# Broadcasting the heads' running maxima with one f32r product in place of a native f32 product

## The chip, the cores and the metric

The kernel runs on one core of one Trainium2 chip, as a single launch. The metric is the device time of that launch in microseconds: the median of three runs.

## What is computed

Two layers of a hybrid trunk over 256 latent and 256 context tokens of width 1024. Each layer has a mixer (four mLSTM heads, a Fourier branch, a convolution branch, one output projection) and a channel mixer: a dense SwiGLU in layer 0, a top-2-of-8 expert SwiGLU in layer 1. The change lies in the mLSTM heads. Per head and direction the reference needs, for every pair of a query t and a key s, a stabilised decay

```
dmat = where(tril, bcum[t] - bcum[s] + ig[s], -inf)
m_t  = max(bcum[t] + m0, max over s of dmat)
s    = (q . k) * exp(dmat - m_t)
```

The kernel writes the exponent as a[s] - M[t], where a = ig - bcum and M[t] is the running maximum of a up to t. a[s] is a number per partition (the bias of an activation), M[t] is a row that must stand on all 128 partitions. That row is what the change is about. Both layers do this for 4 heads in 2 directions; layer 0 for 512 tokens, layer 1 for the 256 latent tokens alone.

## The kernel before

The order of the work is written out by hand: one program for each engine, and semaphores between them.

**Weights.** SyncE streams units of 1 MB (some of 0.5 MB) into six slots, `raw`. The load of unit n waits until unit n-6 has been used (L603). For most units ScalarE makes the rounded part `wH` (L1214) and VectorE the rest `wL` (L1641), and TensorE multiplies three times in f32r (`exact`, L649 to L651): rounded by rounded, rounded by rest, rest by rounded. The units of the modulation matrix `w_mod` are used straight from `raw` in native f32 by `mod_half_chunk` (L674), which signals the slot free itself. The weight units are numbered in the order of their use.

**Gates.** `gates` (L1716, VectorE) works on rows of 8 partitions (2 directions by 4 heads) by 512 tokens, `rowsg[0]` to `rowsg[5]`: a running sum for each direction (L1734), a = ig - sum (L1743, L1744), a running maximum of a (L1736) into `rowsg[4]` and `rowsg[5]`, and the floor -sum - M (L1748), after which it signals `gate_rows`. Each step is a `link`: VectorE waits for its own last instruction. TensorE's `gate_transposes` (L765, L766) waits for `gate_rows`, after the projections of k. In layer 0 VectorE then splits two weight units, waits in `gated` (L1761) for the sigmoid of the last `cg` projection, and runs the 31 taps of the convolution (L1774, L1777), between which more units are split. In layer 1 some taps come ahead of `gates` and the rest after it. `conv_norm` (L1785) follows the taps and waits for TensorE's `conv_mean` (L850), which stands among the projections of v or o.

**Heads.** `heads` on TensorE (L794) goes through 8 turns t = 2 * head + direction. A turn holds: `running_max(t+1)` (L808) after ScalarE's decay of turn t (`e_ready`); two half chunks of `w_mod` (L674, 8 instructions each); in odd turns the scores q.k of the next head (L802), after VectorE has weighed turn t (`p_ready`); in even turns from 2 on a wait for VectorE's `normalise` of the head before (`hs_ready`); then `read_values(t)` (L819). So the product of `running_max(1)`, (3), (5), (7) is issued in an even turn and that of (2), (4), (6) in an odd one; `running_max(0)` stands ahead of all turns. In an even turn the order is maximum, two half chunks, values; in an odd one half chunk, maximum, half chunk, scores, values.

What waits for the product: VectorE's `differences` (L1827, mask - M), then ScalarE's `decay` (L1407, L1409: the exponentials), then VectorE's `weigh` (L1839). `normalise` (L1853 to L1867) runs on VectorE between `weigh(t)` and `differences(t+1)` of even turns. In layer 1 the splits of one unit of `w_out` (ScalarE L1214, VectorE L1641) stand right after decay(0) and weigh(0); they free the slot for which the load of the sixth of the 16 `w_mod` half chunks waits.

The product itself, native f32, stationary a 0/1 column of the identity repeated 128 times, moving the 8 rows:

```python
mm(bank[3][:, lo:hi], ident[0:8, d * MH + h:d * MH + h + 1].to_broadcast([8, P]),
   rowsg[4 + d][:, lo:hi], start=True, stop=True).then_inc(mbc_mm[layer], 1)
```

Of the kernel before, what the change touches and what calls it, by code (L numbers as in the profile page):

```python
# [17 lines left out]
P = 128  # L18
# [4 lines left out]
TOK = CTX + LAT  # L23
# [4 lines left out]
MH = 4  # L28
# [69 lines left out]
def key_blocks(direction, tb):  # L98

    if direction == 0:  # L100
        return list(range(tb + 1))
    return {0: [0, 1], 1: [1], 2: [0, 1, 2, 3], 3: [0, 1, 3]}[tb]


def build(nc, x, c, ctx, c_ctx, norm1_g, norm2_g, w_mod, b_mod, w_in, b_gate, mlstm_norm_g, conv_dw, conv_db,
# [4 lines left out]
    ALU = mybir.AluOpType  # L110
# [4 lines left out]
    with es:  # L115
# [3 lines left out]
        def sem(name):  # L119
            return es.enter_context(nc.semaphore(name))  # L120

        def per_layer(name):
            return [sem(f"{name}_{layer}") for layer in range(LAYERS)]


        f32r = mybir.dt.float32r
        base = [nc.sbuf_base]

        def at_byte(name, offset, shape, dt=f32):
            return nc.alloc_sbuf_tensor_at(name, shape, dt, offset=offset)  # L130

        def put(name, shape, dt=f32):

            start = -(-base[0] // 32) * 32
            n = 4
            for d in shape[1:]:
                n *= d
            base[0] = start + n
            return at_byte(name, start, shape, dt)
# [18 lines left out]
        nitems = put("nitems", [1, 2], i32)  # L158
        scrap = put("scrap", [1, 1])
        tokc = put("tokc", [P, LTB])  # L160
        slot_tok = put("slot_tok", [P, 1], mybir.dt.uint32)
        hx_rows = nc.dram_tensor("hx_rows", (LAT, D), f32).ap()
        NOROW = 2 * NE * P
# [11 lines left out]
        ident = const[:, C_ID:C_ID + P]  # L175
# [11 lines left out]
        def u(name, at, shape, dt=f32, region=area):  # L187

            return at_byte(name, region + 4 * at, shape, dt)
# [3 lines left out]
        rows = u("rows", 0, [P, 3, P], region=h_at)  # L193
# [17 lines left out]
        condz = u("condz", 12424, [P, KT, CONDW])  # L211
        pair = u("pair", 12424 + KT * CONDW, [P, QUAD])
        rowsg = [u(f"rowsg{r}", 9352 + 512 * r, [8, TOK]) for r in range(6)]
        gates16 = u("gates16", 9352 + 4 * 512, [16, TOK])
        sigo = u("sigo", 9352, [P, NTB, MW])
        prob = u("prob", 0, [P, 2, NTB, TOK], region=h_at)
# [47 lines left out]
        def f(ap):  # L264

            return ap.bitcast(f32)

        bank = [es.enter_context(nc.psum_tensor(f"bank{i}", [P, NCOL], f32)) for i in range(8)]


        const_in = sem("const_in")
# [32 lines left out]
        gate_rows = sem("gate_rows")  # L304
# [9 lines left out]
        mbc_mm = per_layer("mbc_mm")  # L314
# [205 lines left out]
        def output_count(layer, kind, i):  # L520
            return outputs_of[layer].index((kind, i)) + 1
# [4 lines left out]
        def head_unit(layer, t, which):  # L526

            return GROUPS[layer + 1][1] - 2 * MH + t, which
# [14 lines left out]
        def cols(layer, both):  # L543

            return (0, TOK) if layer == 0 or both else (CTX, TOK)
# [97 lines left out]
        def _(pe):  # L643
            mm = nc.tensor.matmul
# [33 lines left out]
            def mod_chunk(layer, g):  # L678
                if layer == 0:
                    mod_half_chunk(g, 0)  # L680
                    mod_half_chunk(g, 1)
# [112 lines left out]
            def heads(layer):  # L794
                lo, hi = cols(layer, False)
                tbs = range(NTB) if layer == 0 else range(LTB, NTB)

                def scores(h):
                    for s in range(NTB):
                        a, z = (lo, hi) if s < 2 else (CTX, TOK)  # L800
                        o = bank[s][:, a:z] if s < 2 else bank[2][:, (s - 2) * LAT:(s - 1) * LAT]
                        last = mm(o, kT[:, h, s * P:(s + 1) * P], qT[:, h, a:z], start=True, stop=True)  # L802
                    last.then_inc(score_mm[layer], 1)

                def running_max(t):

                    h, d = divmod(t, 2)
                    mm(bank[3][:, lo:hi], ident[0:8, d * MH + h:d * MH + h + 1].to_broadcast([8, P]),  # L808
                       rowsg[4 + d][:, lo:hi], start=True, stop=True).then_inc(mbc_mm[layer], 1)

                def read_values(t):
                    h, d = divmod(t, 2)
                    for tb in tbs:
                        idx = d * NTB + tb
                        b = bank[5 + idx // 3]
                        o = b[:, (idx % 3) * 129:(idx % 3) * 129 + 129]
                        keys = key_blocks(d, tb)
                        for n, s in enumerate(keys):
                            last = mm(o, prob[:, d, s, tb * P:(tb + 1) * P], vtok[:, s, h, :],  # L819
                                      start=n == 0, stop=n == len(keys) - 1)  # L820
                    last.then_inc(out_mm[layer], 1)

                pe.wait_ge(gate_cols[layer], 2)
                pe.wait_ge(ycat_ready[layer], 4)
                pe.wait_ge(proj_ready[layer], len(outputs_of[layer]))
                scores(0)
                running_max(0)
                mod_chunk(layer, CHUNK0 + 3)

                for t in range(2 * MH):  # L830
                    if t % 2:
                        mod_half_chunk(*head_unit(layer, t, 0))
                    if t < 2 * MH - 1:
                        pe.wait_ge(e_ready[layer], t + 1)
                        running_max(t + 1)
                    if t % 2 == 0:
                        mod_half_chunk(*head_unit(layer, t, 0))
                    mod_half_chunk(*head_unit(layer, t, 1))
                    pe.wait_ge(p_ready, 2 * MH * layer + t + 1)
                    if t % 2 and t < 2 * MH - 1:  # L840
                        scores(t // 2 + 1)
                    if t % 2 == 0 and t:
                        pe.wait_ge(hs_ready[layer], t // 2)
                    read_values(t)
# [771 lines left out]
        def _(dve):  # L1616
            V = nc.vector
            steps = [0]

            def link(ins):  # L1620

                steps[0] += 1
                ins.then_inc(dve_step, 1)
                dve.wait_ge(dve_step, steps[0])

            def mark(ins):
# [2 lines left out]
                ins.then_inc(dve_step, 1)  # L1629
                return steps[0]  # L1630

            split = [0]

            def low_to(n):
# [81 lines left out]
            def gates(layer, ahead=0):  # L1716

                R = [r[:, :] for r in rowsg]
                dve.wait_ge(ln_ready, layer + 1)

                link(V.scalar_tensor_tensor(R[1], R[1], 0.0, R[2], ALU.min, ALU.subtract))
                onesrow = ones[0:8, 0:1].to_broadcast([8, TOK])

                def run(d, o, src, first, kind):

                    if d == 0:
                        spans = [slice(0, TOK)]
                    else:
                        spans = [slice(CTX - 1, None, -1), slice(TOK - 1, CTX - 1, -1)]
                    init = first  # L1730
                    for s in spans:
                        a = src[:, s]
                        if kind == "sum":
                            link(V.tensor_tensor_scan(o[:, s], onesrow[:, s], a, init, ALU.mult, ALU.add))  # L1734
                        else:
                            link(V.tensor_tensor_scan(o[:, s], a, a, init, ALU.max, ALU.max))  # L1736
                        init = o[:, 0:1]

                dve.wait_ge(proj_mm[layer], output_count(layer, "gf", 0))
                for d in range(2):  # L1740
                    run(d, R[2 + d], R[1], 0.0, "sum")
                low_to(ahead)
                link(V.tensor_tensor(R[1], R[0], R[3], ALU.subtract))  # L1743
                link(V.tensor_tensor(R[0], R[0], R[2], ALU.subtract))  # L1744
                for d in range(2):
                    run(d, R[4 + d], R[d], NEG, "max")
                for d in range(2):
                    ins = V.scalar_tensor_tensor(R[2 + d], R[2 + d], -1.0, R[4 + d], ALU.mult, ALU.subtract)  # L1748
                    if d == 0:
                        link(ins)  # L1750
                    else:
                        ins.then_inc(gate_rows, 1)

            def gated(layer):

# [592 lines left out]
```

## Time and profile before

| what | value |
|---|---|
| median of 3 runs | 1696.69 us (1696.45 to 1696.89) |
| the profiled execution | 1692.11 us |
| its span | 1690.2 us, mean granted clock 0.991 |
| TensorE busy | 1636.1 us (97%) |
| VectorE busy | 1130.4 us (67%) |
| ScalarE busy | 895.3 us (53%) |
| mean from HBM | 245 GB/s |

How to read it. A product in native f32 shows as two MATMUL records and two LDWEIGHTS records for each instruction of the program, one in f32r as one of each. Matmuls are pipelined and their ends are modelled, so distances between starts say more than durations. The chain of waits follows the work that ended last back to what released it; a piece that stands in it is on the path that sets the end. The profiled execution took 1.9 us more than its span, which lies before and after it.

### The profile page before, as it was taken

The page shows a single profiled execution, that of the slowest core. Times are in us where ns is not written, and L with a number is a line of the kernel's source. Part 1 is how long each engine was busy: PE and PEld are TensorE (multiplying, and loading weights), DVE is VectorE, ACT ScalarE, POOL GpSimd, SP SyncE. Part 2 cuts the span into 40 slices and gives each one's busy share as a digit, 9 for nine tenths or more (in the row PEclk, how much of TensorE's full clock was granted, in tenths as well). Part 3 has the DMA queues.
Part 4 walks back from the last instruction along what each step waited for, and adds up shares of the span by engine and source line. Part 5 has one row for each costly group of instructions (what it writes and reads, how often), then busy time and mean ns, then how long its engine had stood idle before and what let it go on. Part 6 is the DMA issues. An engine that isn't in the chain of part 4 may idle for free.

```text
span 1690.2 us, 22709 instructions
## 1 busy us (share of the span) xinstructions
PE 1636.1 (97%) x8733; PEld 1335.2 (79%) x8733; DVE 1130.4 (67%) x1236; ACT 895.3 (53%) x879; POOL 16.2 (1%) x16
## 2 busy tenths in 40 slices
PE   5899999999999999999999999999999999999997
PEld 2688757988888999989577878878787878878886
DVE  3785355632222333695557889898888889888888
ACT  3523532422122322554347777687777767777775
POOL 0000000000000000000000000000000000000020
PEclk9999999999999999999999999999999999999999
DMA  9535394344422222233856999999999999999994
GB/s 350 166 100 199 131 329 139 105 145 125 124 94 81 100 100 74 90 126 124 297 177 223 390 335 379 383 346 377 347 388 342 385 374 343 382 353 376 355 390 187
DMA packets 226539, 415.44 MB, mean 246 GB/s; under 512 B 8576, under 2 KB 90792, under 8 KB 226472
## 3 DMA queue, kind: packets, MB, share of 16 engines
q1 hardware_dynamic: 222864, 403.85, 67.1%
q0 software_dynamic: 1584, 5.77, 0.9%
q10 hardware_dynamic: 2024, 4.87, 0.7%
q8 instruction: 49, 0.80, 0.2%
q14 instruction: 18, 0.15, 0.0%
HBM read 403.45 MB, written 11.01 MB: 245 GB/s over the span
## 4 chain that ended last, share of the span: by engine, by line
PE 89%; DVE 4%; ACT 3%; DMA 1%; issue 1%; ACTq 0%; DVEq 0%; SPq 0%
PE bank L1093 17%; PE bank L649 13%; PE bank L650 12%; PE bank L651 12%; PE bank L1134 9%; PE bank L1097 9%; PE bank L1140 5%; PE bank L674 2%; PE bank L819 2%; DVE wL L2196 1%; PE bank L1062 1%; PE bank L802 1%; DMA raw<-in_w_in_dram 1%; ACT wH L1214 1%; ACT wH L1561 1%
## 5 line engine op out<-in xcount | busy, mean ns | idle before, releaser
L2196 DVE TENSOR_TENSOR wL<-raw,wH 128x2048 fp32r<-128x2048 f32 x262 | 594.9, 2289 | 85.3 <-ACT wH L1561 84.4
L1561 ACT ACTIVATE wH<-raw 128x2048 fp32r<-128x2048 f32 x262 | 500.1, 1917 | 137.0 <-PE bank L1097 62.0
L1093 PE MATMUL bank<-wH,hTeH 128*128 128x512 f32 x704 | 281.0, 399 | 1.4 <-ACT wH L1561 1.4
L1093 PE MATMUL bank<-wH,hTeL 128*128 128x512 f32 x704 | 278.2, 395 | 0.0
L1641 DVE TENSOR_TENSOR wL<-raw,wH 128x2048 fp32r<-128x2048 f32 (+1 forms) x67 | 151.1, 2258 | 167.0 <-ACT wH L1214 166.7
L649 PE MATMUL bank<-hH,wH 128*128 128x512 f32 (+1 forms) x624 | 232.2, 372 | 7.0 <-DVE wL L1641 6.7
L650 PE MATMUL bank<-hL,wH 128*128 128x512 f32 (+1 forms) x624 | 230.9, 370 | 0.0
L651 PE MATMUL bank<-hH,wL 128*128 128x512 f32 (+1 forms) x624 | 230.8, 370 | 0.0
L1214 ACT ACTIVATE wH<-raw 128x2048 fp32r<-128x2048 f32 (+1 forms) x67 | 126.0, 1884 | 144.6 <-PE bank L651 132.2
L1097 PE MATMUL bank<-wL,hTeH 128*128 128x512 f32 x704 | 193.3, 396 | 1.2 <-DVE wL L2196 1.2
L1097 PEld LDWEIGHTS bank<-wL,hTeH 128*128 128x128 f32 x704 | 131.4, 187 | 35.8 <-DVE wL L2196 4.2
L1093 PEld LDWEIGHTS bank<-wH,hTeH 128*128 128x128 f32 x704 | 132.0, 188 | 34.2 <-ACT wH L1561 4.1
L1093 PEld LDWEIGHTS bank<-wH,hTeL 128*128 128x128 f32 x704 | 132.1, 188 | 30.6
L649 PEld LDWEIGHTS bank<-hH,wH 128*128 128x128 f32 x624 | 117.7, 189 | 31.1 <-DVE wL L1641 7.2
L651 PEld LDWEIGHTS bank<-hH,wL 128*128 128x128 f32 x624 | 117.8, 189 | 22.0
L650 PEld LDWEIGHTS bank<-hL,wH 128*128 128x128 f32 x624 | 117.8, 189 | 21.6
L1134 PE MATMUL bank<-wH,actTH 128*128 128x512 f32 x352 | 112.6, 400 | 0.0
L1134 PE MATMUL bank<-wH,actTL 128*128 128x512 f32 x352 | 110.4, 395 | 0.0
L649 PE MATMUL bank<-a0H,wH 128*128 128x256 f32 x352 | 99.1, 281 | 0.0
L650 PE MATMUL bank<-a0L,wH 128*128 128x256 f32 x352 | 98.9, 281 | 0.0
L651 PE MATMUL bank<-a0H,wL 128*128 128x256 f32 x352 | 98.9, 281 | 0.0
L1140 PE MATMUL bank<-wL,actTH 128*128 128x512 f32 x352 | 96.5, 395 | 0.9 <-DVE wL L2196 0.9
(289 smaller groups left out, 2092.6 us busy)
## 6 DMA issues: line engine op xcount, KB each, us to landing
raw<-in_moe_w_gate_up_dram SPq DMA_DIRECT2D x160, 1024.0 KB
raw<-in_moe_w_down_dram SPq DMA_DIRECT2D x88, 1024.0 KB
raw<-in_w_mod_dram SPq DMA_DIRECT2D x48, 1024.0 KB
raw<-in_w_in_dram SPq DMA_DIRECT2D x22, 1024.0 KB
raw<-in_ffn_w_gate_up_dram SPq DMA_DIRECT2D x44, 512.0 KB
raw<-in_moe_w_gate_up_dram SPq DMA_DIRECT2D x32, 512.0 KB
raw<-in_ffn_w_down_dram SPq DMA_DIRECT2D x11, 1024.0 KB
raw<-in_w_out_dram SPq DMA_DIRECT2D x8, 1024.0 KB
```

The source lines that it names most:

```text
L649: mm(o, stationary[0], moving[0], start=start, stop=False)
L650: mm(o, stationary[0], moving[1], start=False, stop=False)
L651: return mm(o, stationary[1], moving[0], start=False, stop=stop)
L674: last = mm(mod_bank[QUAD * j:QUAD * (j + 1), :], condz[:, 4 * half + j, at:at + QUAD], w[:, j, :], start=g == first and half == 0, stop=g ...
L1093: mm(o, hTe[m][:, k, :], w[:, i, :], start=k == 0 and m == 0, stop=False)
L1097: last = mm(o, hTe[0][:, k, :], w[:, i, :], start=False, stop=k == KT - 1)
L1134: mm(bank[4 + half][:, :], actT[m][:, i, :], w[:, j, half * NCOL:(half + 1) * NCOL], start=i == 0 and m == 0, stop=False)
L1140: last = mm(bank[4 + half][:, :], actT[0][:, i, :], w[:, j, half * NCOL:(half + 1) * NCOL], start=False, stop=i == NHT - 1)
L1214: act_fn(unit_cols(wH, m % SPL, name), unit_cols(raw, at % RAW, name), ACT.Copy).then_inc(high_ready, 1)
L1561: act_fn(wH[:, half, :], raw[:, r, :], ACT.Copy).then_inc(high_ready, 1)
L1641: V.tensor_tensor(unit_cols(wL, m % SPL, name), unit_cols(raw, at % RAW, name), f(unit_cols(wH, m % SPL, name)), ALU.subtract).then_inc(un ...
L2196: V.tensor_tensor(wL[:, half, :], raw[:, r, :], f(wH[:, half, :]), ALU.subtract).then_inc(unit_ready, 1)
```

## The change

`running_max` becomes one f32r product over 40 partitions. VectorE makes its moving operand in `gates`: partitions 32 to 39 of `maxrows[d]` hold the maxima rounded to f32r, partitions 0 to 7 the rest, partitions 8 to 31 zeros. `maxrows[d]` starts at the bytes of `rowsg[4 + d]`, so the rest is written over the maxima. The stationary operand has ones at both places, so that the sum gives rounded part plus rest. `gate_rows` is signalled after the new steps.

```diff
+        pickrow = put("pickrow", [40, 8], f32r)
...
+        maxrows = [u(f"maxrows{d}", 9352 + 512 * (4 + d), [40, TOK], f32r) for d in range(2)]
...
                     h, d = divmod(t, 2)
-                    mm(bank[3][:, lo:hi], ident[0:8, d * MH + h:d * MH + h + 1].to_broadcast([8, P]),
-                       rowsg[4 + d][:, lo:hi], start=True, stop=True).then_inc(mbc_mm[layer], 1)
+                    mm(bank[3][:, lo:hi], pickrow[:, d * MH + h:d * MH + h + 1].to_broadcast([40, P]),
+                       maxrows[d][:, lo:hi], start=True, stop=True).then_inc(mbc_mm[layer], 1)
...
+            dve.wait_ge(const_in, 16)
+            link(V.memset(f(pickrow[:, :]), 0.0))
+            for at in (0, 32):
+                link(V.tensor_copy(pickrow[at:at + 8, :], ident[0:8, 0:8]))
+
             split = [0]
...
                 dve.wait_ge(proj_mm[layer], output_count(layer, "gf", 0))
+                for rows in maxrows:
+                    link(V.memset(f(rows[:, :]), 0.0))
                 for d in range(2):
                     run(d, R[2 + d], R[1], 0.0, "sum")
...
                     ins = V.scalar_tensor_tensor(R[2 + d], R[2 + d], -1.0, R[4 + d], ALU.mult, ALU.subtract)
-                    if d == 0:
-                        link(ins)
-                    else:
-                        ins.then_inc(gate_rows, 1)
+                    link(ins)
+                for d in range(2):
+                    link(V.tensor_copy(maxrows[d][32:40, :], R[4 + d]))
+                for d in range(2):
+                    link(V.tensor_tensor(maxrows[d][0:8, :], R[4 + d], f(maxrows[d][32:40, :]), ALU.subtract))
+                dve.sem_inc(gate_rows, 1)
```

## Rows read from the trace of the kernel before

**Rows 1.** Who waited for whom, whole span: us in total, times, longest.
```profile
ACT wH L1561 <- PE bank L1097: 62.0, 92, 0.9
```

**Rows 2.** All instructions of L808: duration min/median/max in ns, forms.
```profile
L808 PE MATMUL bank<-rowsg,const x32: 374/587/691, 206.5 to 839.7; 8*128 8x512 f32 x16, 8*128 8x256 f32 x16
```

**Rows 3.** The chain of waits, layer 0, heads: start us, us, what.
```profile
206.58 1.06 PE bank L808 x2
...
210.95 1.12 PE bank L808 x2
```

**Rows 4.** Timeline, layer 0, turns 2 and 3: start, us, engine, line, operation, [idle before].
```profile
228.06 1.11 DVE L1867 SCALAR_TENSOR_TENSOR Hs<-bank,rden,Hs 128x128 f32<-128x128 f32 x4
...
229.32 2.47 PE L819 MATMUL bank<-vtok,prob 128*128 128x129 f32 x20 [0.39 <-DVE Hs L1867]
...
232.43 1.75 DVE L1839 TENSOR_TENSOR prob<-prob,bank 128x128 f32<-128x128 f32 x5 [2.66 <-ACT prob L1409]
...
234.76 2.85 PE L802 MATMUL bank<-qT,kT 128*128 128x512 f32 x8
```

**Rows 5.** The chain of waits, layer 1, heads.
```profile
806.77 0.99 PE bank L808 x2
807.75 3.20 PE bank L674 x16
...
813.71 0.62 PE bank L808 x2
...
843.73 1.85 PE bank L674 x16
```

**Rows 6.** Timeline, layer 1, turn 2.
```profile
820.30 0.60 DVE L1867 SCALAR_TENSOR_TENSOR Hs<-bank,rden,Hs 128x128 f32<-128x128 f32 x2
...
821.22 1.83 PE L819 MATMUL bank<-vtok,prob 128*128 128x129 f32 x14
```

**Rows 7.** The chain of waits, f32r beside f32 in three places.
```profile
68.42 0.23 PE bank L650
...
152.66 0.32 PE bank L649
...
302.88 0.12 PE bank L651
303.00 0.86 PE bank L697 x4
```

**Rows 8.** Timeline of VectorE, layer 0, end of the gates and what follows.
```profile
80.14 1.39 DVE L1748 SCALAR_TENSOR_TENSOR rowsg<-rowsg,rowsg 8x512 f32<-8x512 f32 x2
81.46 4.48 DVE L1641 TENSOR_TENSOR wL<-raw,wH 128x2048 fp32r<-128x2048 f32 x2
91.25 1.42 DVE L1761 TENSOR_TENSOR apad<-apad,sigc 128x512 f32<-128x512 f32 x2 [5.32 <-ACT sigc L1341]
```

**Rows 9.** Timeline of VectorE, layer 1, after the gates.
```profile
746.66 2.27 DVE L1641 TENSOR_TENSOR wL<-raw,wH 128x2048 fp32r<-128x2048 f32 x1
...
776.63 0.85 DVE L1785 TENSOR_TENSOR acc<-acc,bank 128x256 f32<-128x256 f32 x2 [6.67 <-PE bank L850]
```

**Rows 10.** Timeline of VectorE at the start.
```profile
0.93 0.47 DVE L1967 MEMSET condz<- 128x496 f32 x1 [0.93 <-PEq L2335]
12.15 0.69 DVE L1970 COPY xT<-bank 128x512 f32<-128x512 f32 x1 [10.76 <-PE bank L979]
```

**Rows 11.** DMA issues of the first 20 us: KB, us from issue to landing.
```profile
const<-constants_dram SPq DMA_DIRECT2D x1, 468.5 KB, 4.4
```

**Rows 12.** Timeline of SyncE's queue, layer 1, heads: first issue, us to the last.
```profile
810.87 21.66 SPq L472 DMA_DIRECT2D raw<-in_w_mod_dram  x11
```

**Rows 13.** The chain of waits: a lone transfer of 1 MB, release to landing.
```profile
137.52 5.09 DMA raw<-in_w_in_dram
```

**Rows 14.** Windows of 5 us; the last three columns: granted clock, DMA share, GB/s.
```profile
210.00:215.00 5.00, 4.05 (x20) 1.18 (x21) 2.28 (x5) 2.59 (x10) 0.00 (x0) 0.81 1.05 387
...
835.00:840.00 5.00, 5.00 (x33) 3.55 (x32) 2.50 (x12) 1.68 (x5) 0.00 (x0) 1.00 1.06 388
```

## The prediction

> **What bounds the kernel now.** TensorE is busy for 97% of the span. From about 900 us to the end, in the experts, ScalarE splits weights only as fast as TensorE frees the buffers [rows 1]; the other waits there are shorter. So time won ahead of the experts is not given back in them: TensorE, not the stream of weights, sets their pace. I read next the instructions of the line that changes, then the chain of waits around them, and where the chain leaves TensorE the timeline.
>
> L808 has 32 matmul records for 16 products of the program, eight of 512 columns in layer 0 and eight of 256 in layer 1 [rows 2]. The chain of layer 0 holds five of the eight: those of `running_max(0)` and (1) [rows 3] and three alike, (2), (4) and (6), at 1.05 us each. The other three, (3), (5) and (7), stand in turns where VectorE's `normalise` ends last: it ends at 229.17 and the values start at 229.32, with TensorE 0.39 us idle ahead of them [rows 4]. The chain of layer 1 holds all eight [rows 5]: (0) and (2) to (7) at about 0.62 us, and (1), at a low clock, at 0.99.
>
> **The product.** A native f32 product of 512 columns takes 1.05 us, one of 256 columns 0.62. Two f32 products of 256 columns one behind the other take 0.86, 0.43 each (L697) [rows 7]; so some 0.19 us of each L808 is the way into it, not its columns. An f32r product takes 0.23 us at 512 columns and 0.12 at 256, and the first f32r product behind native `w_mod` products 0.32 at 256 columns, 0.20 more [rows 7]. The new product comes out at 0.23 + 0.20 = 0.43 us and at 0.12 + 0.20 = 0.32: it gives back 0.62 us at 512 columns and 0.30 at 256. No row has f32r over 40 partitions with a repeated column. Best case: it costs nothing to enter, 0.23 and 0.12, which gives 0.82 and 0.50. Worst case: it goes as slowly as the f32 product and gives nothing. I take 0.43 and 0.32, since rows 7's L649 is the same switch, behind the same line that precedes L808 in odd turns. The f32 product that follows pays nothing more: L697 behind f32r starts after the usual 0.12.
>
> **Layer 0.** Products (0), (1), (2): 3 x 0.62 = 1.86 us. (0) and (1) are followed by VectorE and ScalarE in the chain, which wait for the product and simply move with it. Products (4) and (6) are followed by the scores of the next head, which also wait for VectorE's weighing. That ends at 232.43 + 1.75 = 234.18; the scores start at 234.76 [rows 4]. Taking the 0.15 us between the end of `normalise` and the start of the values as the cost of such a release, only some 0.5 to 0.55 of the 0.62 can be used: 2 x 0.55 = 1.1. Products (3), (5), (7): nothing, cover 0.39 us of idle that grows to 1.0. Sum 3.0 us.
>
> **Layer 1.** Product (0): 0.30. Product (1), at a lower clock, gives more, I take 0.5 (between 0.30 and 0.99 - 0.32 = 0.67). (2), (4), (6): 0.90; the weighing is done over 1 us ahead. (3), (5), (7) meet `normalise`, which ends at 820.90, 0.32 ahead of the values [rows 6]; less 0.15 for the release, 0.2 each, 0.6. TensorE's own sum is 2.3 us.
>
> **But here a transfer is next.** In this stretch the weights come at 388 GB/s, DMA busy throughout [rows 14]. A unit of 1.05 MB takes 2.70 us at that rate. The lone transfer took 5.09 us [rows 13], so 2.39 are fixed. The eleven loads from 810.87 on [rows 12] are half chunks 6 to 16 of 16; the last lands at about 810.87 + 2.39 + 11 x 2.70 = 842.96. TensorE starts its last half chunk at the middle of the last L674 piece, 843.73 + 0.93 = 844.66 [rows 5]: 1.7 us to spare. The loads begin when VectorE has split the unit behind decay(0) and weigh(0), so they move only with product (0), 0.30 us earlier. TensorE would come 2.3 us earlier, but can't use more than 1.7 + 0.3 = 2.0. I take 1.9 us, and expect a wait of some 0.4 us at the last L674.
>
> **VectorE's new work.** In `gates`, per layer: two memsets of 512 columns at 0.49 (0.47 for 496 [rows 10]), two copies and two subtractions on 8 x 512 at 0.68 each like L1748 [rows 8]; with the added links 3.8 us. In layer 0 VectorE is then idle for 5.32 us ahead of L1761 [rows 8], which covers it. Behind the new work and ahead of that idle time stand the splits of the two q units: they end at 85.9 + 3.8 = 89.7, the first of them at 87.5, and TensorE wants the first after the projection for which L1761 waits, at about 90.5. In layer 1 the taps move back by 3.8 us against 6.67 of idle time ahead of L1785 [rows 9]. The split of the first v unit moves from 746.66 to 750.5 and ends at 752.8; TensorE begins v at 759. The later splits move as much and have more room; two loads of `w_mod` that they release, of 759.08 and 767.62, land 30 us before their use. `gate_rows` comes at about 85 and 747 us, its waiter L765 stands at 135.3 and 758.7. Cost: 0. Without that cover each layer would pay 3.8 us.
>
> At the start the new wait for the constants (4.4 us from issue at 0.75 [rows 11]) moves `condz`'s memset from 0.93 to about 5.3, with a memset of 8 columns and two tiny copies ahead of it, below 1 us in all; VectorE is idle until 12.15 [rows 10], and ScalarE's first write to `condz` is later still. Cost: 0. No DMA is added, SyncE and POOL keep their order; the last bytes of TensorE's operand are written in place.
>
> **Sum.** 3.0 + 1.9 = 4.9 us less. The profiled execution took 1692.11 us, so the changed kernel would take 1687.2 in one like it; that execution lies 4.6 us under the median of the runs shown, and I carry the difference over: 1696.7 - 4.9 = 1691.8.
>
> **The rivals.** A measurement of this kernel can tell about 0.2%, 3.4 us, from no change.
>
> (A) *The gain drowns*: below 3.4 us. It needs 0.10 us more per counted product than I take, or a clock that falls once. Against: the f32r rows; for: three switches of precision in a turn and an operand form that no row has. If entering costs 0.20 us more on the way out too, 13 counted products lose 2.6 us and it ends at -2.3, 1694.4.
>
> (B) *The clock.* TensorE's pause of 1.47 us ahead of product (1) in layer 0 is followed by a granted clock of 0.81 as a mean of 5 us [rows 14], a mix of the two levels 2.4 and 1.2 GHz. In layer 1 the same place shows its price: 3.20 us for sixteen records that take 1.85 later, 0.99 for a product that takes 0.62 [rows 5], together 1.7 us. The Trainium skill (TensorE: Matmul & The Clock Gate, section HAM oscillation) says that pauses which recur between bursts of work can throttle TensorE anew each time. In this kernel a faster product lengthens the pause in turns 2, 4, 6 of layer 0 from 0.39 to 1.0 us and adds one at the last half chunk of layer 1. One fall leaves 3.2 us of gain, two 1.5; from three on the change loses. With a fall in each of turns 2, 4, 6 of layer 0, in the same turns of layer 1 and at the last transfer, 7 x 1.7 = 11.9, it ends 7.0 slower, 1703.7. Against: the pauses of 0.39 leave the clock at 1.00 now, and 1.0 us is shorter than the 1.47 that cost something.
>
> (C) *The product is not faster*, as it fills zeros into 40 partitions and may go in two passes: 1696.7. Against: L649 to L651, one record for each instruction, over 128 partitions.
>
> (D) *All of it counts*: no slack ends the gain, 8 x 0.62 + 8 x 0.30 = 7.4 us, up to 1689.3. Against: the idle 0.39 in rows 4.
>
> **How the numbers follow.** The forecast, 3.5 to 6 us less, gets 0.60; (D) 0.05; (A) with the single falls of the clock 0.22; (C) 0.06; (B) with three falls or more 0.07, of which 0.05 slower by over 0.2%. Faster by over 0.2% 0.65, within 0.2% 0.30, slower 0.05. The range holds the forecast, (D) in part and most of (A) and (C): 1689.5 to 1696.5.
>
> **What would show it.** L808 with 16 matmul records near 0.4 and 0.3 us; distances at L808 in the chain of 0.43 and 0.32; the idle time ahead of L819 in turns 2, 4, 6 of layer 0 grown to about 1.0, with `normalise` still ahead; in layer 1 a short wait of TensorE for a `w_mod` transfer near the last half chunk, `normalise` ending last in even turns; VectorE idle for some 1.5 us ahead of L1761 in layer 0 and 2.9 ahead of L1785 in layer 1; a granted clock of 1.00 through the rest of the heads. I am wrong if the clock drops in those turns, if L808 keeps two records, or if the heads of either layer shrink by less than 1.5 us.

## The result and the profile after

The kernel before ran at 1696.79 us (median of 4 runs on the same chip, 1696.45 to 1698.2), the changed one at 1671.05 us (4 runs, 1670.6 to 1671.47). The ratio is 0.985, with a 95% interval of 0.9839 to 0.9862: 25.7 us less, where 4.9 were forecast. The profiled executions differ less, 1690.2 against 1669.3 us of span, as that of before lay 4.6 us under its median. The stages below add up to this difference of 20.9.

| stage, by starts of its lines | before, us | after, us | difference |
|---|---|---|---|
| start to the first scores of layer 0 | 203.76 | 205.85 | +2.1 |
| heads of layer 0, to the first transposition of their output (L883) | 72.53 | 67.73 | -4.8 |
| output projection and dense SwiGLU, to layer 1 | 411.92 | 407.60 | -4.3 |
| norm and projections of layer 1 | 113.60 | 114.05 | +0.45 |
| heads of layer 1, to the same line | 51.94 | 51.56 | -0.4 |
| to the first expert product | 45.29 | 45.38 | +0.1 |
| experts, to their last product | 778.07 | 763.69 | -14.4 |
| tail | 13.09 | 13.48 | +0.4 |

The change touches the heads and the gates. 18.7 of the 20.9 us come from the dense stage and the experts, where not one instruction was changed. In the changed kernel lines up to the new allocation stand as before, those of TensorE's program 2 further down (L808 is L810, L649 to L651 are L651 to L653, L1093 is L1095, L1134 is L1136), those of VectorE's `heads` 11 further down and its split of weights 7 (L1641 is L1648).

First the product itself, in the changed kernel: all instructions of its line, then the chain of waits in the heads of layer 0 and of layer 1 (start us, us, what).

```profile
L810 PE MATMUL bank<-maxrows,pickrow x16: 379/436/500, 208.6 to 831.2; 40*128 40x512 f32 x8, 40*128 40x256 f32 x8
```

```profile
208.67 0.43 PE bank L810
...
212.41 0.50 PE bank L810
212.91 1.85 PE bank L676 x16
...
231.39 0.43 PE bank L810
...
797.20 0.32 PE bank L810
...
811.31 0.31 PE bank L810
```

One record for each of the 16 products where there were 32 [rows 2]; 0.43 us in place of 1.05 and 0.31 to 0.32 in place of 0.62 [rows 3, 5]. Behind product (1) the sixteen records of L676 take 1.85 us at once.

Then what was not expected. These are windows of the trace: length, then busy time and count of PE, PEld, DVE, ACT and POOL, granted clock, DMA share, GB/s. First the kernel before, in the dense stage and in the experts, then the changed kernel in the same windows.

```profile
420.00:500.00 80.00, 80.00 (x344) 64.47 (x343) 21.53 (x15) 19.07 (x16) 0.00 (x0) 1.00 0.34 106
1100.00:1200.00 100.00, 99.38 (x445) 79.50 (x444) 87.17 (x59) 74.52 (x52) 0.94 (x1) 1.00 0.98 364
```

```profile
420.00:500.00 80.00, 80.00 (x355) 66.24 (x353) 21.95 (x16) 17.61 (x14) 0.00 (x0) 1.00 0.37 114
1100.00:1200.00 100.00, 99.43 (x457) 81.72 (x455) 89.08 (x61) 76.30 (x53) 0.94 (x1) 1.00 1.01 374
```

In both kernels TensorE is busy for 80.00 of 80 us and for 99.4 of 100, at a clock of 1.00, and yet it gets through 355 products in place of 344, and 457 in place of 445. The busy share hides the difference, the count shows it. Taken from the starts of all records, the distance between two f32r products of 512 columns was 231 to 235 ns, median 234, and is now 226 to 227 for four in five of them, median 227; at 256 columns it was 116 to 122, median 117, and is now a sharp 120. The timeline of TensorE shows the first of the two; before:

```profile
449.89 0.40 PE L649 MATMUL bank<-hH,wH 128*128 128x512 f32 x1
...
451.99 0.40 PE L649 MATMUL bank<-hH,wH 128*128 128x512 f32 x1
```

and after:

```profile
449.90 0.39 PE L651 MATMUL bank<-hH,wH 128*128 128x512 f32 x1
...
451.94 0.39 PE L651 MATMUL bank<-hH,wH 128*128 128x512 f32 x1
```

Over nine products that is 2.10 us before and 2.04 after. The experts issue 3168 such products (three lines of 704, three of 352).

What could do this to lines that nobody edited is in the first line of the diff. `put` hands out bytes in order, so the 32 bytes of `pickrow` move every buffer behind it: `slot_tok` and some small ones, then `hH` and `hL`, in whose bytes the operands of the dense stage (`a0H`, `a0L`) lie too, and the area behind them, which holds those of the experts (`hTeH`, `actTH`). `raw`, `wH` and `wL` stay. From `wH` to `hH` it was 61,920 bytes; now it is 61,952, which is 121 x 512.

### The profile page after: what moved, and what is told of

It is laid out like the page before. It is cut to its first block, busy times and chain, and to the rows that moved or that the text cites. A ratio compares the mean times of both kernels' runs of the same rounds, so it can differ in the third digit from the quotient of the medians.

```text
span 1669.3 us, 22694 instructions
## 1 busy us (share of the span) xinstructions
PE 1610.4 (96%) x8717; PEld 1339.5 (80%) x8717; DVE 1136.6 (68%) x1251; ACT 895.2 (54%) x879; POOL 16.2 (1%) x16
## 4 chain that ended last, share of the span: by engine, by line
PE 84%; DVE 6%; DMA 4%; ACT 3%; issue 2%; ACTq 0%; DVEq 0%; SPq 0%
PE bank L1095 15%; PE bank L651 13%; PE bank L652 13%; PE bank L653 12%; PE bank L1136 9%; PE bank L1099 8%; PE bank L1142 4%; DVE wL L2207 2%; PE bank L676 2%; PE bank L821 2%; DMA raw<-in_moe_w_gate_up_dram 1%; ACT wH L1563 1%; PE bank L804 1%; PE bank L1064 1%; DMA raw<-in_w_in_dram 1%
## 5 line engine op out<-in xcount | busy, mean ns | idle before, releaser
L1095 PE MATMUL bank<-wH,hTeH 128*128 128x512 f32 x704 | 278.3, 395 | 2.4 <-ACT wH L1563 2.4
L1095 PE MATMUL bank<-wH,hTeL 128*128 128x512 f32 x704 | 274.6, 390 | 0.0
L1648 DVE TENSOR_TENSOR wL<-raw,wH 128x2048 fp32r<-128x2048 f32 (+1 forms) x67 | 151.1, 2258 | 164.0 <-ACT wH L1216 163.7
L651 PE MATMUL bank<-hH,wH 128*128 128x512 f32 (+1 forms) x624 | 230.4, 369 | 7.0 <-DVE wL L1648 6.7
L653 PE MATMUL bank<-hH,wL 128*128 128x512 f32 (+1 forms) x624 | 229.0, 367 | 0.0
L1095 PEld LDWEIGHTS bank<-wH,hTeH 128*128 128x128 f32 x704 | 132.2, 188 | 31.9 <-ACT wH L1563 5.2
L1095 PEld LDWEIGHTS bank<-wH,hTeL 128*128 128x128 f32 x704 | 132.3, 188 | 26.7
L651 PEld LDWEIGHTS bank<-hH,wH 128*128 128x128 f32 x624 | 118.9, 191 | 29.2 <-DVE wL L1648 7.2
L653 PEld LDWEIGHTS bank<-hH,wL 128*128 128x128 f32 x624 | 118.7, 190 | 19.3
L1136 PE MATMUL bank<-wH,actTH 128*128 128x512 f32 x352 | 110.6, 395 | 0.0
L1136 PE MATMUL bank<-wH,actTL 128*128 128x512 f32 x352 | 108.6, 390 | 0.0
L651 PE MATMUL bank<-a0H,wH 128*128 128x256 f32 x352 | 99.8, 284 | 0.0
L653 PE MATMUL bank<-a0H,wL 128*128 128x256 f32 x352 | 99.6, 283 | 0.0
```

The lines of the kernel that those rows point to most:

```text
L651: mm(o, stationary[0], moving[0], start=start, stop=False)
L653: return mm(o, stationary[1], moving[0], start=False, stop=stop)
L1095: mm(o, hTe[m][:, k, :], w[:, i, :], start=k == 0 and m == 0, stop=False)
L1136: mm(bank[4 + half][:, :], actT[m][:, i, :], w[:, j, half * NCOL:(half + 1) * NCOL], start=i == 0 and m == 0, stop=False)
L1648: V.tensor_tensor(unit_cols(wL, m % SPL, name), unit_cols(raw, at % RAW, name), f(unit_cols(wH, m % SPL, name)), ALU.subtract).then_inc(un ...
```

## The experiments

**The layout:** the new place of these buffers gives the time in the dense stage and the experts, and would without any change to the product. **The product:** the cheaper product and what it shifts (transfers, clock, contention) gives it.

**Either alone.** `layout_only` is the kernel before with `hH` and all behind it 32 bytes on:

```diff
+        base[0] = -(-base[0] // 32) * 32 + 32
         slot_tok = put("slot_tok", [P, 1], mybir.dt.uint32)
```

> The kernel before with 32 bytes left free ahead of slot_tok and nothing else changed: hH, hL and all buffers behind them lie 32 bytes further on, as in the changed kernel. Theory of placement (the f32r products are paced by where their operands lie): distances of 227 ns at 512 columns in place of 234, 120 in place of 117 at 256, and 15 to 22 us less than before. Rival (the shortened instruction stream or the new product paces the later ones): no change, within 3 us of before.

`product_only` is the changed kernel with the old layout (`scrap` and `tokc` share their 64 bytes with `pickrow`):

```diff
-        scrap = put("scrap", [1, 1])
-        tokc = put("tokc", [P, LTB])
+        both = put("both", [P, 1 + LTB])
+        scrap, tokc = both[0:1, 0:1], both[:, 1:1 + LTB]
         pickrow = put("pickrow", [40, 8], f32r)
```

> The changed kernel with all buffers where they were before (pickrow takes the place of tokc, which shares the 32 bytes of scrap). Theory of placement: distances of 234 and 117 ns as before, and only what the new product gives, 2 to 5 us less than before. Rival (new product or shorter stream): 20 to 26 us less, as the changed kernel.

Measured: `layout_only` 1675.14 us, ratio 0.9874 (0.9857 to 0.989); `product_only` 1692.93 us, 0.9978 (0.9968 to 0.9987). The product of the two is 0.985, the ratio of the whole change. The dense stage takes 407.59 us in `layout_only` and 411.92 in `product_only`, the experts 763.56 and 778.03. The windows of `layout_only`:

```profile
420.00:500.00 80.00, 80.00 (x354) 66.27 (x353) 23.84 (x16) 18.33 (x16) 0.00 (x0) 1.00 0.34 106
1100.00:1200.00 100.00, 99.43 (x455) 81.58 (x454) 89.08 (x61) 76.00 (x52) 0.94 (x1) 1.00 0.99 364
```

and those of `product_only`:

```profile
420.00:500.00 80.00, 80.00 (x345) 64.45 (x344) 21.57 (x15) 19.82 (x16) 0.00 (x0) 1.00 0.35 106
1100.00:1200.00 100.00, 99.33 (x443) 79.35 (x442) 86.76 (x58) 74.60 (x52) 0.94 (x1) 1.00 1.00 367
```

The layout it is. The product is worth 2.2 to 5.4 us by the interval, 3.7 by the ratio, the layout (21 us) almost six times as much.

**Which buffers.** The place of `hH` and that of the area behind it can be set apart:

```diff
+        base[0] = -(-base[0] // 32) * 32 + 32
         slot_tok = put("slot_tok", [P, 1], mybir.dt.uint32)
...
-        area = -(-base[0] // 32) * 32
+        area = -(-base[0] // 32) * 32 + 32
```

> The kernel before with hH and hL 32 bytes further on and the region behind them (y1, hTe, actT, y) 64 bytes further on, so that it stands to 64 bytes as before. If it is hH and hL themselves, the dense stage of layer 0 alone gains its 4 us and the experts (264 units) keep 234 ns; if the region behind them is what counts, nothing is gained in the dense stage. Rival (new product or shorter stream): no change.

> The kernel before with hH and hL in place and the region behind them (hTe, actT) 32 bytes further on. Placement: the experts go at 227 ns and gain some 14 us, the dense stage of layer 0 keeps 234 ns. Rival (new product or shorter stream): no change.

`h_only` (both edits) has its `hH` in line with `wH` and its area 32 bytes past that; `area_only` (the second edit alone) the other way round. `h_only`: 1689.36 us, 0.9959 (0.9945 to 0.9973), with a dense window of 354 products and an expert window of 446; `area_only`: 1681.1 us, 0.9912 (0.9896 to 0.9929), 344 and 455. Each stage goes by the place of its own operands: `h_only` has the gain of the dense stage, 0.0041 or 7 us of the whole (4.3 of them in the dense stage of the traces), `area_only` that of the experts, 0.0088 or 15 us. The windows, first `h_only`, then `area_only`:

```profile
420.00:500.00 80.00, 80.00 (x354) 66.24 (x354) 23.84 (x16) 18.40 (x16) 0.00 (x0) 1.00 0.34 106
1100.00:1200.00 100.00, 99.58 (x446) 80.14 (x445) 86.38 (x58) 74.51 (x52) 0.94 (x1) 1.00 0.99 361
```

```profile
420.00:500.00 80.00, 80.00 (x344) 64.45 (x344) 20.87 (x14) 18.24 (x15) 0.00 (x0) 1.00 0.34 109
1100.00:1200.00 100.00, 99.40 (x455) 81.65 (x455) 88.08 (x59) 76.55 (x54) 0.94 (x1) 1.00 1.00 369
```

**How far.** The same edit as `layout_only` with 64, 96 and 160 bytes in place of 32:

> The kernel before with 64 bytes left free ahead of slot_tok: hH, hL and all behind them keep their place within 64 bytes and change it within 128. If 64 bytes are what counts: no change, 234 and 117 ns, within 3 us of before. If any shift does it, or 128 bytes count: about 20 us less.

> The same with 96 bytes: hH and all behind it stand on a multiple of 64 but not of 128 bytes. If 64 bytes are what counts: 227 and 120 ns and 21 us less, like 32 bytes. If 128 bytes are needed: no change or part of it.

> The kernel before with 160 bytes left free ahead of slot_tok: hH and all behind it stand to wH as in layout_only, plus 128 bytes. If the distance between the operands counts within 128 bytes: 227 and 120 ns and 21 us less. If it counts within 256 or 512: another pair of distances and less gain.

1693.94 us, 0.999 (0.998 to 0.9999); 1681.26 us, 0.9914 (0.9898 to 0.9931); 1698.2 us, 1.0011 (1.0001 to 1.0021). In `shift96` the experts are as slow as before (778.65), but the dense stage is faster than in any kernel so far, 401.30 us. Its windows:

```profile
420.00:500.00 80.00, 80.00 (x351) 65.63 (x350) 21.39 (x15) 17.61 (x14) 0.00 (x0) 1.00 0.38 118
1100.00:1200.00 100.00, 99.59 (x446) 80.09 (x445) 87.11 (x59) 73.94 (x50) 0.94 (x1) 1.00 0.99 366
```

Its 512-column products in the dense stage stand 226 to 232 ns apart, its 256-column ones 113 to 118, median 114, against 120 after the change.

**Absolute or relative.** `both_off` moves `wH` by 32 bytes and all from `const` on by 32 more, so that `hH` lies 64 bytes further than before and `wH` 32, which puts them in line again; `w_off` adds `layout_only`'s edit, so that `hH` lies 32 bytes past the line:

```diff
+        base[0] += 32
         wH = put("wH", [P, SPL, UNITW], f32r)
         wL = put("wL", [P, SPL, UNITW], f32r)
+        base[0] += 32
         const = put("const", [P, NCONST])
```

> wH, wL, hH, hL and all behind them 32 bytes off a multiple of 64. If the two operands only have to stand alike: 227 ns and about 21 us less. If each has to stand on 64 bytes: slow as before or slower.

> The kernel before with hH and all behind it on a multiple of 64 bytes (as in the changed kernel), and wH and wL moved 32 bytes off theirs. If every operand has to stand on 64 bytes, or if the two operands have to stand alike: slow, 234 ns, within 4 us of before. If only the buffers behind hH count (their use, not their role): 21 us less.

`both_off` 1675.14 us, 0.9874 (0.9857 to 0.989); `w_off` 1694.87 us, 0.9992 (0.9982 to 1.0001). The dense window of `both_off`, then that of `w_off`:

```profile
420.00:500.00 80.00, 80.00 (x355) 66.26 (x354) 22.33 (x16) 20.17 (x16) 0.00 (x0) 1.00 0.34 106
```

```profile
420.00:500.00 80.00, 80.00 (x344) 64.27 (x343) 20.87 (x14) 18.23 (x15) 0.00 (x0) 1.00 0.35 108
```

`both_off` has its `hH` at the same address as `shift64`, and `w_off` at that of `shift96`, with other times. The place of the one buffer counted from the other decides, not the address of either.

**The period.** `area_only` with 288 bytes in place of 32, so that the experts' operands lie 256 bytes off a multiple of 512:

> The kernel before with only the region behind hL moved, by 288 bytes: it stands 256 bytes off a multiple of 512 from wH. If 256 bytes are the period: experts at 227 ns and 15 us less as area_only. If the period is 512 (or the place where area_only stood is one of few): 231 to 236 ns and no change.

1681.88 us, 0.9914 (0.9898 to 0.9929), experts 763.49 us: as good as in line at 512. All runs together:

| operand's place past `wH`, modulo 256 bytes | dense stage, us | experts, us |
|---|---|---|
| 224 (before, `product_only`; dense also `area_only`, `area_256`) | 411.74 to 411.92 | 778.03 to 778.07 |
| 0 (after, `layout_only`, `both_off` and, below, `after_again`, `early_split`, `more_memsets`; dense also `h_only`, experts also `area_only`, `area_256`, `combined`) | 407.56 to 407.65 | 762.97 to 763.92 |
| 32 (`shift64`, `w_off`; experts also `h_only`) | 409.64 to 409.66 | 778.15 to 778.5 |
| 64 (`shift96`; dense also `combined`, below) | 401.30, 402.25 | 778.65 |
| 128 (`shift160`) | 412.48 | 777.34 |

That the period is 256 was tried in the experts alone. `a0_64`, the changed kernel with `a0H` alone moved by 64 bytes, has no time: `a0H` then lies over bytes of `hH` that are written before it has been read. So the parts of `hH` and `a0H` in the dense stage were not told apart by an experiment.

**The forecast's own steps.** `early_split` takes away the wait for the last transfers of `w_mod` in layer 1: ScalarE splits its unit of `w_out` ahead of decay(0), VectorE ahead of weigh(0), so the loads that follow start sooner.

```diff
-                decay(0)
                 if layer:
                     high_to(place["wout", layer, 0] + SPL)
+                decay(0)
...
-                weigh(0, 0)
                 if layer:
                     low_to(place["wout", layer, 0] + SPL)
+                weigh(0, 0)
```

> The changed kernel with the split of the third w_out unit of layer 1 moved ahead of decay(0) and weigh(0), into idle time of ScalarE and VectorE. If the transfer of the last w_mod half chunk, whose loads start behind that split, is what caps the heads of layer 1: TensorE's waits for it (1.25 and 0.20 us) go, and layer 1's heads shorten by about 1.4 us. If something else caps them: the waits go, the heads don't shorten. Total 0 to 1.5 us less than the changed kernel.

1670.09 us, 0.9838 (0.9822 to 0.9855). The heads of layer 1 take 49.80 us, 1.8 less. Over the whole span the waits for `w_mod`, of weight loads and matmuls added up, fall from 9.3 us in 8 to 4.8 in 3. The row of the changed kernel (what L676 waited for, us, times), then that of `early_split`:

```profile
  DMA raw<-in_w_mod_dram: 9.3, 8
```

```profile
  DMA raw<-in_w_mod_dram: 4.8, 3
```

Yet the span of the profiled execution is the same, 1669.2 us against 1669.3, as the stretch from the heads to the first expert product takes 46.57 us in place of 45.38. The clock is lower there for longer: 0.80 and 0.52 in the windows 880 to 885 and 885 to 890 us, where the changed kernel has 1.00 and 0.66.

`more_memsets` repeats VectorE's new memsets, to find where its cover ends:

```diff
-                for rows in maxrows:
+                for rows in maxrows * 7:
```

> The changed kernel with 12 more memsets of 40x512 per layer in gates, 0.65 us each with its link: 7.8 us more of VectorE per layer. If the idle time ahead of L1772 in layer 0 (3.23 us) and of L1796 in layer 1 (2.58 us) is all the cover there is: layer 1 ends 5.2 us later; layer 0 has more cover behind the taps (the mean of the convolution stands 20 us behind them) and loses 0 to 1, so 5 to 6 us more than the changed kernel. If VectorE's part is paid already: 7.8 us or more per layer.

1683.51 us, 0.9927 (0.991 to 0.9943): some 12 us more than the changed kernel, where 5 to 6 were expected. Twelve memsets more in each layer take 7.8 us. Layer 1 grows by 6 us from the gates to `conv_mean`, about as expected. Layer 0 grows by 5.5 where 0 to 1 were expected, as TensorE now waits for the rest of the first q unit (timeline of TensorE in `more_memsets`), and the clock falls behind that wait (window):

```profile
96.25 0.47 PE L651 MATMUL bank<-hH,wH 128*128 128x512 f32 x1 [3.40 <-DVE wL L1648]
```

```profile
95.00:100.00 5.00, 3.75 (x11) 3.01 (x12) 4.93 (x5) 0.28 (x1) 0.00 (x0) 0.72 0.55 169
```

So the cover in layer 0 ends at that unit, and not where VectorE's 5.32 us of idle time ahead of the convolution are used up: 3.6 us of the change and 7.8 of this run make TensorE wait 3.4, so about 8 of them fitted. The change alone fits with room.

`after_again` is the changed kernel once more, in the last batch of runs:

> The changed kernel beside the others on one chip: 0.985 of before, as in its first timing.

1671.88 us, 0.9858 (0.9843 to 0.9873): the result stands.

**The best of both places.** `combined` is `early_split` with `hH` 64 bytes past the line and the area in line again:

```diff
+        base[0] = -(-base[0] // 32) * 32 + 64
         hH = put("hH", [P, KT, TOK], f32r)
         hL = put("hL", [P, KT, TOK], f32r)
-        area = -(-base[0] // 32) * 32
+        area = -(-base[0] // 32) * 32 + 448
```

> The changed kernel with early_split's order, hH and hL 64 bytes off wH within 128 as in shift96 (its dense stage took 401.3 us in place of 407.6), and the region behind them a multiple of 512 bytes from wH (experts at 227 ns). If each stage keeps to its own placement: 6.3 us less from the dense stage and 1 to 2 from layer 1's heads, about 1663.5 us, 0.980 of before. If the placements disturb each other: no better than the changed kernel.

1661.79 us (5 runs, 1659.17 to 1664.72), 0.9801 (0.9788 to 0.9815): faster than both kernels, and 1.7 us less than expected. Dense stage 402.25, experts 762.97. Its windows have the dense count of `shift96` and the expert count of the changed kernel:

```profile
420.00:500.00 80.00, 80.00 (x351) 65.69 (x350) 20.86 (x14) 17.60 (x14) 0.00 (x0) 1.00 0.36 113
1100.00:1200.00 100.00, 99.42 (x457) 81.78 (x455) 88.57 (x60) 76.39 (x53) 0.94 (x1) 1.00 1.01 374
```

## Why the prediction was wrong

**The step that failed** is one that the prediction took for nothing without saying so. It costed "No DMA is added", the wait, the memsets and the copies at the start, but not the allocation, and it took every f32r row of before (0.23 and 0.12 us) as the pace of after too. That is the pace of more than 7,000 products: 1,360 on each of L649 to L651 and 3168 in the experts. `layout_only` has nothing of the change but that allocation and gives 0.9874, some 21 us. The forecast was 1691.8 us with a range down to 1689.5, and none of the rivals, not even the one in which all of the product's gain counts, came near 1671.05. What the forecast did add up, the product, gave 2.2 to 5.4 us in `product_only`, against its 4.9.

**The cost of the product: right.** 0.43 and 0.32 us were forecast, 0.43 and 0.31 to 0.32 came out. "The f32 product that follows pays nothing more" is borne out by L676 behind it.

**Layer 0: right at equal clock.** -3.0 us forecast. Against `layout_only`, whose clock is 1.00 there too, the heads take 67.73 in place of 70.65, -2.9. Against the kernel before it is -4.8, as that one had the fall of the clock at product (1), which rows 14 show (0.81) and which the changed kernel lacks:

```profile
210.00:215.00 5.00, 3.53 (x31) 0.94 (x24) 2.28 (x5) 2.59 (x8) 0.00 (x0) 1.00 1.05 387
```

The forecast did not count on that. The pause of 1.47 us ahead of product (1) is there in both kernels. Of the ten profiled executions with the old product five show this fall, of the six with the new one none; that the faster product prevents it is not shown.

Products (3), (5) and (7) gave nothing, as forecast: the idle time ahead of the values grew from 0.39 to 1.02 us, with `normalise` still last (timeline):

```profile
227.93 1.24 PE L821 MATMUL bank<-vtok,prob 128*128 128x129 f32 x9 [1.02 <-DVE Hs L1878]
```

**Layer 1: the gain of the products right, the transfer mis-sized.** The forecast counted 2.3 us of gain and let the transfer take 0.4 of it, so 1.9. To the start of the last values the heads take 45.26 us in the kernel before, 44.82 after and 44.85 in `product_only`: only 0.4 came, below the 1.5 that the prediction named as a sign of being wrong. In `layout_only` it is 46.72, and the difference to that, 1.9, would be luck to go by: its clock was low for longer. Windows of the kernel before, of `layout_only` and of the changed kernel:

```profile
805.00:810.00 5.00, 3.23 (x14) 0.89 (x18) 2.73 (x5) 3.48 (x6) 0.00 (x0) 0.70 0.01 3
810.00:815.00 5.00, 5.00 (x40) 2.25 (x32) 2.87 (x7) 1.77 (x6) 0.00 (x0) 0.95 0.60 189
```

```profile
800.00:805.00 5.00, 2.76 (x10) 0.89 (x14) 2.66 (x6) 3.47 (x6) 0.00 (x0) 0.69 0.01 3
805.00:810.00 5.00, 5.00 (x30) 2.85 (x26) 2.92 (x6) 1.67 (x5) 0.00 (x0) 0.62 0.51 147
```

```profile
800.00:805.00 5.00, 5.00 (x28) 2.21 (x29) 3.77 (x6) 2.25 (x3) 0.00 (x0) 0.66 0.01 3
805.00:810.00 5.00, 5.00 (x34) 2.87 (x33) 1.76 (x6) 2.72 (x9) 0.00 (x0) 1.00 1.01 342
```

What the clock lacks to 1.00, times 5 us, adds up to 1.7 or 1.8 us before, after and in `product_only` (0.86 and 0.80), and to 3.5 in `layout_only`. So before and after can be compared here. What held the gain back were two waits for the transfer (timeline of TensorE), with the transfer in the chain:

```profile
826.67 1.07 PE L676 MATMUL bank<-raw,condz 128*32 128x512 f32 x8 [0.20 <-DMA raw<-in_w_mod_dram]
...
837.50 1.06 PE L676 MATMUL bank<-raw,condz 128*32 128x512 f32 x8 [1.25 <-DMA raw<-in_w_mod_dram]
```

```profile
823.36 14.10 DMA raw<-in_w_mod_dram
```

```profile
803.98 4.29 SPq L474 DMA_DIRECT2D raw<-in_w_mod_dram  x5
```

From the first issue, 803.98, to the last landing, 837.45, it took 33.5 us. The forecast's 2.39 + 11 x 2.70 makes 32.1. With the same 33.5 us the last load of the kernel before would land at 844.3, an estimate, 0.3 us ahead of its use where the forecast counted on 1.7. `early_split` shows the price, at the same lack of clock in the heads: without the waits they take 43.07 us to the last values, 1.8 less than after and 2.2 less than before. So 2.2 of the 2.3 us were there, and the transfer took 1.8 of them, not 0.4. The whole kernel gains 1.0 to 1.8 by the medians (1670.09 against 1671.05 and 1671.88), which the intervals do not tell apart from nothing.

**VectorE: right that it costs nothing, off in sizes.** The memset with its link takes 0.65 us, the rounded copy 0.44, the subtraction 0.70; 3.6 us in all where 3.8 were forecast (timeline of VectorE after, layer 0, then layer 1):

```profile
73.86 0.48 DVE L1748 MEMSET maxrows<- 40x512 f32 x1 [0.17 <-DVE rowsg L1728]
...
83.36 0.87 DVE L1760 CAST maxrows<-rowsg 8x512 fp32r<-8x512 f32 x2
84.26 1.40 DVE L1762 TENSOR_TENSOR maxrows<-rowsg,maxrows 8x512 fp32r<-8x512 f32 x2
...
93.53 1.42 DVE L1772 TENSOR_TENSOR apad<-apad,sigc 128x512 f32<-128x512 f32 x2 [3.23 <-ACT sigc L1343]
```

```profile
769.59 0.85 DVE L1796 TENSOR_TENSOR acc<-acc,bank 128x256 f32<-128x256 f32 x2 [2.58 <-PE bank L852]
```

Of the idle time 3.23 and 2.58 us are left (1.5 and 2.9 forecast); in layer 0 TensorE itself came later here, by the fall of the clock at 65 to 75 us told below. `more_memsets` shows that in layer 0 the cover that counts is the first q unit, which the forecast had at 87.5 us against a use at about 90.5, and not the 5.32 us.

**The clock (rival B): it did not come.** Three pauses of 1.0 us in layer 0 and the one of 1.25 in layer 1 left it at 1.00. The Trainium skill (TensorE: Matmul & The Clock Gate, section HAM oscillation) says that pauses recurring between bursts of work can throttle TensorE anew each time; the trace does not show it for pauses of this length. Where the clock did fall is at 65 to 75 us, ahead of the heads, in windows of the changed kernel:

```profile
65.00:70.00 5.00, 4.22 (x8) 1.56 (x9) 2.97 (x2) 3.25 (x6) 0.00 (x0) 0.67 0.23 48
70.00:75.00 5.00, 5.00 (x16) 3.95 (x15) 1.65 (x3) 4.75 (x5) 0.00 (x0) 0.65 0.43 166
```

It stood at 1.00 there in the kernel before, `shift96` and `combined`, but at 0.81 in `layout_only`, which lacks the new instructions, and `combined` has them. So the fall is not the product's. It goes with the +2.1 us of the first stage, which takes 201.81 to 203.76 us in those three kernels and 204.97 to 207.99 in the others, `more_memsets` aside. What decides it stays open.

**The pair of executions.** The median differences are 4.8 us larger than those of the spans, because before's profiled execution was quick for its kernel. The mean granted clock goes with it: of all the executions of the kernel before on record, the two quickest (spans of 1689.8 and 1690.2 us) have 0.991, the others 0.989 (1692.3 to 1694.3) down to 0.987 (1694.7 to 1695.6). In which stage the clock fell in those was not traced.

## What to carry to other kernels

A new buffer, however small, moves everything allocated behind it; compare a change with a version that has the same layout, or take the count of products in a gapless window of both traces, before crediting its mechanism. Where TensorE bounds a kernel, the place of one operand of its products counted from the other is a knob worth trying in steps of 32 bytes over 256, for each stage by itself. A cover lasts until the bounding engine first wants something that the delayed engine makes; how long the delayed engine stands idle does not tell it. And compare the granted clock of a stage in both traces before crediting a difference of 1 to 2 us there.

## What the hardware showed unexpectedly

The distance between f32r products that each load their own weights depends on where the operands lie against each other: at 512 columns 227 ns where they stand alike modulo 256 bytes, and 229 to 238 at 224, 32 or 128 bytes. At 64 bytes it is 226 to 232 in the dense stage and 231 to 236 in the experts. At 256 columns it is 120 ns alike, 117 at 224 and 114 at 64 bytes. So the best place differs with the length of the product, and as counted here between the stages. But the count hides a role: in the dense stage the operand whose place is given is the moving one and `wH` the stationary one, in the experts it is the other way round. The projections of v, where `hH` is stationary, show that the roles matter: at 32 their 256-column products take 116 to 123 ns, as those of `a0H` do at 224, and at 224 they take 113 to 120, as those of `a0H` do at 32. So 64 in the experts may be what 192 would be in the dense stage, where it was not run. The Trainium skill (SBUF — State Buffer, section Operand start alignment) asks for a start at a multiple of the element size, which is four bytes here; every layout above fulfils it, and they lie 3% apart in pace. Why the chip does this stays open: two reads of the memory that meet would be one story, and no run here tells it from others.

The experts gain less than the medians promise. 3168 products x 7 ns are 22 us, and 14.4 came. Neighbouring products that stand less than 240 ns apart do so by 233.2 ns on the mean before and 227.5 after, as about one in eight is still at 229 or more; over 3112 neighbours that makes 17.9 us. Longer distances went from 84 to 105 and take 3.6 us back: some products now wait, as for ScalarE's splits at L1095, where TensorE's idle time is 2.4 us against 1.4 at L1093 before. The share of DMA in the window is 1.01, against 0.98 before; whether it has a part was not tried.
